# Head sums from a high and a low fp32r part in one layer kernel

## The edit

All three kinds of head sum take their input as two fp32r parts. ScalarE copies the fp32 tile into an fp32r tile (the high part), VectorE subtracts it from the fp32 tile (the low part), and TensorE runs two fp32r products with an fp32r copy of the block matrix, which is made once. The high and low parts lie in memory that is free at that time. The key sum moves from position 5 to 7 of its slab, the bonus sum from 4 to 7, the attention sum from 4 to 6; what uses the key norm moves one position later, and the scaling of q and k two.

```diff
+K_SUM_AT, KEYS_AT, BONUS_AT, FOX_SUM_AT = 7, 10, 7, 6
...
+    def pe_block_sum(high, low):
+        nc.tensor.matmul(aux[:], blocks_r[:], high, start=True, stop=False)
+        return nc.tensor.matmul(aux[:], blocks_r[:], low, start=False, stop=True)
...
-        if kind == 1 and kt == 5:
-            pe.wait_ge(S("k_square_ready"), f + 1)
+        if kind == 1 and kt == K_SUM_AT:
+            if isinstance(g, int) and f == 0:
+                pe.wait_ge(S("blocks_rounded"), 1)
+            pe.wait_ge(S("k_square_low_ready"), f + 1)
             pe.wait_ge(S("a_ready"), f + 1)
-            nc.tensor.matmul(aux[:], const(C_BLK), t1[:], start=True, stop=True).then_inc(S("k_sum_done"), 1)
-        if kind == 2 and kt == 4:
-            pe.wait_ge(S("rk_ready"), f + 1)
+            pe_block_sum(B_high[:, ft, :], t1_low[:]).then_inc(S("k_sum_done"), 1)
+        if kind == 2 and kt == BONUS_AT:
+            pe.wait_ge(S("rk_low_ready"), f + 1)
             pe.wait_ge(S("k_sum_ready"), f + 1)
-            nc.tensor.matmul(aux[:], const(C_BLK), t1[:], start=True, stop=True).then_inc(S("bonus_done"), 1)
+            pe_block_sum(bonus_high[:, ft, :], t1_low[:]).then_inc(S("bonus_done"), 1)
...
+        if 0 <= c < 4 and kt == FOX_SUM_AT:
+            pe.wait_ge(S("fox_square_low_ready"), 4 * g + c + 1)
...
-            nc.tensor.matmul(aux[:], const(C_BLK), t1[:], start=True, stop=True).then_inc(S("fox_sum_done"), 1)
+            pe_block_sum(t2_high[:], t1_low[:]).then_inc(S("fox_sum_done"), 1)
...
         if kind == 1 and kt == 1:
             act.wait_ge(S("k_mixed"), f + 1)
             nc.scalar.activation(t1[:], t2[:], ACT.Square, scale=gp_col(K_K)).then_inc(S("k_square_ready"), 1)
-        if kind == 1 and kt == 6:
+            act.wait_ge(S("k_square_ready"), f + 1)
+            nc.scalar.activation(B_high[:, ft, :], t1[:], ACT.Copy).then_inc(S("k_square_high_ready"), 1)
+        if kind == 1 and kt == K_SUM_AT + 1:
...
+        if kind == 2 and kt == 2:
+            act.wait_ge(S("rk_ready"), f + 1)
             if not (isinstance(g, int) and g == 0):
                 act.wait_ge(S("y_plus_bonus"), 2 * g)
+            nc.scalar.activation(bonus_high[:, ft, :], t1[:], ACT.Copy).then_inc(S("rk_high_ready"), 1)
+        if kind == 2 and kt == BONUS_AT + 1:
...
+            act.wait_ge(S("fox_square_ready"), 4 * g + c + 1)
+            nc.scalar.activation(t2_high[:], t1[:], ACT.Copy).then_inc(S("fox_square_high_ready"), 1)
-        if 0 <= c < 4 and kt == 5:
+        if 0 <= c < 4 and kt == FOX_SUM_AT + 1:
...
+    def low_part(high):
+        return nc.vector.tensor_tensor(t1_low[:], t1[:], high.bitcast(F32), ALU.subtract)
...
+        if kind == 1 and kt == 2:
+            dve.wait_ge(S("k_square_high_ready"), f + 1)
+            low_part(B_high[:, ft, :]).then_inc(S("k_square_low_ready"), 1)
+        if kind == 2 and kt == 3:
+            dve.wait_ge(S("rk_high_ready"), f + 1)
+            low_part(bonus_high[:, ft, :]).then_inc(S("rk_low_ready"), 1)
-        if kind == 1 and kt == 5:
+        if kind == 1 and kt == K_SUM_AT:
             dve.wait_ge(S("k_sum_done"), f + 1)
...
-        if kind == 1 and kt == 9:
+        if kind == 1 and kt == KEYS_AT:
...
-        if 0 <= c < 4 and kt == 6:
+        if 0 <= c < 4 and kt == 3:
+            dve.wait_ge(S("fox_square_high_ready"), 4 * g + c + 1)
+            low_part(t2_high[:]).then_inc(S("fox_square_low_ready"), 1)
+        if 0 <= c < 4 and kt == FOX_SUM_AT + 2:
```

More of the change, by code:

```diff
@@ L90 @@
 C_COL = C_I16 + SB * SB
+SIZES = {"low": (SEQ,), "high": (SEQ,), "high_pair": (2, SEQ)}
 PAR = {}
@@ L134, in layer, with rounded @@
     at = [(nc.sbuf_base + 63) // 64 * 64]
+    home = {}
+    def rounded(name, of):
+        return nc.alloc_sbuf_tensor_at(f"{name}_of_{of}", [P, *SIZES[name]], F32R, offset=home[of])
     def sb(name, shape, dt=F32):
@@ L138, in sb @@
         t = nc.alloc_sbuf_tensor_at(name, shape, dt, offset=at[0])
+        home[name] = at[0]
         at[0] += (size + 31) // 32 * 32
@@ L248, in layer @@
     small = sb("small", [P, 64])
+    blocks_r = sb("blocks_r", [P, P], F32R)
+    t1_low, t2_high = rounded("low", "t1"), rounded("high", "t2")
+    B_high, bonus_high = rounded("high_pair", "B_t"), rounded("high_pair", "bonus")
     psum = [nc.alloc_psum_tensor(f"bank{i}", [P, SEQ], F32) for i in range(8)]
@@ L392, in pe_fox_prep @@
     def pe_fox_prep(pe, s, kt, g):
-        if kt != 4 or s < 6:
-            return
-        if s == 6:
+        if s == 6 and kt == 4:
             yield from pe_values(pe, 2 * g + 1)
-            return
         c = s - 7
-        if c < 4:
-            pe.wait_ge(S("fox_square_ready"), 4 * g + c + 1)
+        if 0 <= c < 4 and kt == FOX_SUM_AT:
+            pe.wait_ge(S("fox_square_low_ready"), 4 * g + c + 1)
             if c == 0:
@@ L405, in pe_fox_prep @@
                 pe.wait_ge(S("fox_rstd_ready"), 4 * g + c)
-            nc.tensor.matmul(aux[:], const(C_BLK), t1[:], start=True, stop=True).then_inc(S("fox_sum_done"), 1)
-        else:
+            pe_block_sum(t2_high[:], t1_low[:]).then_inc(S("fox_sum_done"), 1)
+        if c == 4 and kt == 4:
             pe.wait_ge(S("fox_rstd_ready"), 4 * g + 4)
@@ L644, in act_rwkv_prep @@
             nc.scalar.activation(t1[:], t1[:], ACT.Exp, scale=-0.5, bias=cb(CB_KK)).then_inc(S("k_rnorm_ready"), 1)
-        if kind == 2 and kt == 5:
-            act.wait_ge(S("bonus_done"), f + 1)
+        if kind == 2 and kt == 2:
+            act.wait_ge(S("rk_ready"), f + 1)
             if not (isinstance(g, int) and g == 0):
                 act.wait_ge(S("y_plus_bonus"), 2 * g)
+            nc.scalar.activation(bonus_high[:, ft, :], t1[:], ACT.Copy).then_inc(S("rk_high_ready"), 1)
+        if kind == 2 and kt == BONUS_AT + 1:
+            act.wait_ge(S("bonus_done"), f + 1)
             nc.scalar.activation(bonus[:, ft, :], aux[:], ACT.Copy).then_inc(S("bonus_ready"), 1)
@@ L835, in dve_rwkv_prep @@
                                            op0=ALU.mult, op1=ALU.mult).then_inc(S("key_step"), 1)
-        if kind == 1 and kt == 10:
+        if kind == 1 and kt == KEYS_AT + 1:
             dve.wait_ge(S("key_step"), 6 * f + 2)
@@ L841, in dve_rwkv_prep @@
             nc.vector.tensor_tensor(B_t[:, ft, :], t1[:], pi_t[:], ALU.mult).then_inc(S("key_step"), 1)
-        if kind == 1 and kt == 11:
+        if kind == 1 and kt == KEYS_AT + 2:
             nc.vector.tensor_scalar(a_t[:], a_t[:], -1.0, gp_col(K_A), ALU.add, ALU.mult
@@ L848, in dve_rwkv_prep @@
                                            ).then_inc(S("key_step"), 1)
-        if kind == 1 and kt == 12:
+        if kind == 1 and kt == KEYS_AT + 3:
             dve.wait_ge(S("key_step"), 6 * f + 6)
@@ L1453, in _ @@
                 act_arrival_lora(act, n - 1)
+            act.wait_ge(S("consts_landed"), 32)
+            nc.scalar.activation(blocks_r[:], const(C_BLK), ACT.Copy).then_inc(S("blocks_rounded"), 1)
             def group(g, gp):
```

## The program it belongs to

```python
kk = heads(k * k_k)
kk = kk / jnp.maximum(jnp.linalg.norm(kk, axis=-1, keepdims=True), 1e-12)
...
bonus = jnp.sum(rh * kh * r_k, axis=-1, keepdims=True) * vh
...
q = rmsnorm(heads(q), q_norm_g)
k = rmsnorm(heads(k), k_norm_g)
```

## Where the time went without the edit

| | before |
|---|---|
| time, median of 3 runs | 2814.06 us (2809.74 to 2815.24) |
| profiled execution | 2801.76 us, span 2799.9 us, granted clock 0.994 |
| PE busy | 2716.4 us (97%) |
| DVE busy | 1151.8 us (41%) |
| ACT busy | 1010.6 us (36%) |
| PE busy in the 900 us from 60 to 960 us | 851.6 us |
| DVE busy there | 424.4 us |
| ACT busy there | 388.4 us |
| PE busy in the 1839 us from 960 to 2799 us | 1823.8 us |

### Profiler output for the unedited kernel

How to read it: one execution, slowest core, us unless ns; L and a number is a source line. 1 busy time by engine, 2 the same in 40 slices (tenths; PEclk the granted TensorE clock), 3 DMA queues, 4 the chain that set the end, 5 groups by cost and what they waited for, 6 DMA issues and landing times.

```text
span 2799.9 us, 41048 instructions
## 1 busy us (share of the span) xinstructions
PE 2716.4 (97%) x15562; PEld 2161.5 (77%) x15562; DVE 1151.8 (41%) x1693; ACT 1010.6 (36%) x1435; POOL 217.1 (8%) x348
## 2 busy tenths in 40 slices
PE   7999999999999999999999999999999999999998
PEld 5776766676666678888888888888888888888787
DVE  6642652553553443533333333333333333334443
ACT  5424533543534433533222333223332222234421
POOL 2000110110120110200000000000000000011300
PEclk9999999999999999999999999999999999999999
DMA  4221231222212333322233222332223322223232
GB/s 165 76 84 57 68 84 42 77 72 59 72 60 78 125 111 103 106 97 97 83 96 106 97 97 86 96 109 95 94 91 92 109 97 94 92 86 109 97 118 79
DMA packets 108120, 255.91 MB, mean 91 GB/s; under 512 B 35272, under 2 KB 37832, under 8 KB 108008
## 3 DMA queue, kind: packets, MB, share of 16 engines
q1 hardware_dynamic: 105904, 247.10, 27.8%
q0 software_dynamic: 2112, 7.34, 0.7%
HBM read 245.43 MB, written 8.98 MB: 91 GB/s over the span
## 4 chain that ended last, share of the span: by engine, by line
issue 59%; PE 29%; DVE 5%; ACT 4%; DMA 2%; SPq 1%; POOL 1%; DVEq 0%; POOLq 0%; ACTq 0%
PE bank L302 7%; PE bank L299 7%; PE bank L303 7%; PE bank L338 4%; PE bank L460 1%; PE bank L489 1%; ACT w_hi L287 1%; SPq L1209 1%; DVE w_lo L294 1%; PE bank L476 1%; DMA x_raw<-xT 1%; SPq L1223 0%; DVE acc_x L1591 0%; DMA solved_scratch<-solved 0%; PE bank L438 0%
## 5 line engine op out<-in xcount | busy, mean ns | idle before, releaser
L294 DVE TENSOR_TENSOR w_lo<-raw,w_hi 128x1024 fp32r<-128x1024 f32 (+1 forms) x484 | 544.1, 1127 | 945.6 <-ACT w_hi L287 940.7
L287 ACT ACTIVATE w_hi<-raw 128x1024 fp32r<-128x1024 f32 (+1 forms) x484 | 471.3, 975 | 989.8 <-PE bank L303 950.5
L299 PE MATMUL bank<-hn_hi,w_hi 128*128 128x512 f32 x1664 | 648.1, 389 | 0.0
L303 PE MATMUL bank<-hn_hi,w_lo 128*128 128x512 f32 x1664 | 647.3, 389 | 0.0
L302 PE MATMUL bank<-hn_lo,w_hi 128*128 128x512 f32 x1664 | 647.3, 389 | 0.0
L299 PE MATMUL bank<-in_hi,w_hi 128*128 128x512 f32 x1088 | 465.7, 428 | 48.5 <-DVE in_lo L1579 11.6
L302 PE MATMUL bank<-in_lo,w_hi 128*128 128x512 f32 x1088 | 442.7, 407 | 0.0
L303 PE MATMUL bank<-in_hi,w_lo 128*128 128x512 f32 x1088 | 428.5, 394 | 0.0
L303 PEld LDWEIGHTS bank<-hn_hi,w_lo 128*128 128x128 f32 x1664 | 312.4, 188 | 65.2
L302 PEld LDWEIGHTS bank<-hn_lo,w_hi 128*128 128x128 f32 x1664 | 312.4, 188 | 65.1 <-issue 0.5
L299 PEld LDWEIGHTS bank<-hn_hi,w_hi 128*128 128x128 f32 x1664 | 312.4, 188 | 65.1 <-issue 0.5
(11 more groups left out here) (233 smaller groups left out, 2104.3 us busy)
## 6 DMA issues: line engine op xcount, KB each, us to landing
raw<-w_gu SPq DMA_DIRECT2D x176, 512.0 KB, 3.4
raw<-w_mix SPq DMA_DIRECT2D x116, 512.0 KB, 3.6
raw<-w_down SPq DMA_DIRECT2D x64, 384.0 KB, 3.1
raw<-w_down SPq DMA_DIRECT2D x64, 320.0 KB, 2.8
raw<-ple_gate SPq DMA_DIRECT2D x32, 512.0 KB, 3.5
raw<-w_mix SPq DMA_DIRECT2D x28, 384.0 KB, 3.3
x_raw<-xT SPq DMA_DIRECT2D x4, 1024.0 KB, 11.9
h_t<-xT SPq DMA_DIRECT2D x4, 1024.0 KB, 6.0
```

The costliest lines, as they stand in the source:

```text
L287: nc.scalar.activation(w_hi[:, ring_slots(par2, half), 0:cols[half]], raw[:, half, 0:cols[half]], ACT.Copy).then_inc(hi_ready, 1)
L294: nc.vector.tensor_tensor(w_lo[:, s, 0:cols[half]], raw[:, half, 0:cols[half]], w_hi[:, s, 0:cols[half]].bitcast(F32), ALU.subtract).then_ ...
L299: nc.tensor.matmul(out, w_h, x_hi, start=start, stop=False, skip_group_check=True)
L303: return nc.tensor.matmul(out, w_l, x_hi, start=False, stop=stop, skip_group_check=True)
```

## A guess before measuring

The prediction took TensorE, with its nearly unbroken product stream, to bound the kernel where the change acts. It summed 14 + 5 - 6 - 3 = 10 us gained, giving 2804 us, range 2792 to 2814.

## Measured

New time over old: 1.0053, so slower.

| | before | after |
|---|---|---|
| time, median of 5 runs | 2809.74 us (2807.93 to 2815.24) | 2825.11 us (2820.70 to 2827.19) |
| ratio after / before | | 1.0053, 95% interval 1.0041 to 1.0066 |
| profiled execution | 2801.76 us, span 2799.9 us | 2820.70 us, span 2818.9 us |
| granted clock, whole span | 0.994 | 0.989 |
| PE busy | 2716.4 us | 2717.8 us |

The kernel became slower by 0.5%, 15.4 us. Both profiled executions were quick ones, that of before by 8.0 us against its median and that of after by 4.4, so the two spans differ by 19.0 us and not by 15.4.

A forecast was written before the change was run, and what follows sets the result against it.

The forecast's parts named there:

- About 14 us from cheaper sums: TensorE's 32 head sums: two fp32r products take about 0.5 us less each, at most 16 us, counted as 14.
- I expect the bonus waits to grow from 10 to about 16 us: TensorE at the bonus sum: input about 2.6 us later against 2.0 us of positions, key work slipping; 6 us lost.
- Since the key sum comes later: VectorE's key work ahead of the bonus input slips because the key sum comes later; no separate size given.
- Key and attention waits mostly go, 5 us: TensorE's waits for key (2.3 us) and attention (4.3 us) inputs mostly go, covered by two positions; 5 us gained.
- 3 us more in the recurrence: Recurrence of slabs 9 to 11: only there added copies and subtractions lie on TensorE's path; 3 us charged.
- The other side that the prediction named, 2825 us: Queues of VectorE and ScalarE slip: 22 us in bonus waits, 8 in recurrence lost, against 14+5 gained; slower: 0.09.

## Review

### Why the prediction was wrong

The prediction was 2804 us, 10 us faster than before; measured were 2825.1 us, 15.4 us slower than the 2809.7 us before.

**The main cause.** The split puts a ScalarE copy and a VectorE subtraction, each 128x512, into the one chain that TensorE already waited for: k, key sum, key work, evacuation, bonus input, bonus sum, nearly all of it in VectorE's program order. TensorE's wait for the bonus grew from 10.0 us in 5 waits to 29.5 us in 8, and its clock is granted at half behind six of them. The cheaper sums gave 12.8 us and the waits of all kinds took 17.9, which leaves some 10 of the 15.4 us for the clock. With the bonus sum moved to position 12 and nothing else changed, where its input is nearly always ready, these waits fell to 1.6 us and the kernel took 2796.9 instead of 2825.1 us, 28.3 us less and 0.4% below the kernel before. Undoing the bonus's split and place alone gave 2815.8 us, undoing the keys' alone 2812.1 us: both have a part.

Step by step:

- **"About 14 us from cheaper sums"** held, at 12.8 us. An undisturbed fp32 sum took 0.86 us of the stream and the two fp32r products 0.46; behind a wait it was 0.97 and 0.57. Either way 0.40 us is saved, 12.8 us in 32 sums. The prediction set the 0.97 of a sum behind a wait against an undisturbed 0.46, which made it 0.5.
- **"I expect the bonus waits to grow from 10 to about 16 us"** is the step that failed, by the slip of the key work. The prediction expected the bonus's low part 2.6 us later and TensorE at the bonus sum three positions or 2.0 us later, and so some 6 us more over the 8 sums; the slip from the keys it named without a price. The first part was right: input ready to low part took 2.5 us. But the split of the keys stands in the same chain one slab earlier. VectorE idles 1.45 us for the high copy of the keys, subtracts, and then has both weight subtractions back to back, so that it takes the key sum out 5.1 us behind k instead of 3.6. And the cheaper key sum brings TensorE 0.4 us earlier to the bonus sum. In the first group the wait so went from 1.95 to 4.20 us, and 1.8 us of the growth come from the keys: with the bonus sum wholly as before, but the keys split and their sum moved, it was 3.75 us; with the keys as before and only the bonus split and moved, 2.40 us. In the later groups three sums that had not waited now waited 2.49 us each, and the three others went from 2.0 to 4.55 us: there the bonus's own split took 4.2 us and not 2.5, as its copy stands behind attention's exponential on ScalarE. All eight together came to 29.5 us.
- **"Since the key sum comes later"**, the reason given for the slip, is not what set it here. With the key sum back at position 5, still split, its result was taken out 5.1 us behind k as well, and the kernel took 2824.8 us: VectorE's queue, with the wait for the copy and the low part in it, decides. Only with no split at all does the later position show by itself, as 0.4 us in the first group and 1.4 us at the three key sums in slab 1 of the later groups.
- **"Key and attention waits mostly go, 5 us"** was half right. The key waits went, 2.3 to 0 us. Those of attention grew from 4.3 to 7.2 us.
- **"3 us more in the recurrence"** did not come: waits for ScalarE's results there fell from 11.2 (U_t) to 6.8 us (bk_tok), and those for VectorE's state stayed at 6.6 and 6.9.
- **The clock was not in the sum at all.** In the two profiled executions the time lost at the half clock rose by 13.7 us up to 1000 us, about as much as all that the cheaper sums gave; by the medians it is about 10 us. Waits and cheaper sums alone would have made the kernel 5 us slower (17.9 - 12.8). The Trainium skill, "TensorE: Matmul & The Clock Gate", section "HAM oscillation — how this bites in real kernels", has it that idle gaps in TensorE cost clock behind them. The half clock behind six of the eight bonus waits agrees. It should have been priced as soon as waits of 2 us were forecast to grow.

The other side that the prediction named, 2825 us, came true in number and half in cause: 19.5 of its 22 us more in bonus waits, but the clock in place of the 8 us in the recurrence. The number has luck in it too, as it was a loss of 11 us on top of 2814.06 us, and the loss was 15.4 us from 2809.74.

The gain was also capped from another side. With the bonus sum at position 12 the same lateness of VectorE stood at attention's transposes, 15.5 us of waits up to 4.1 us each. And at these positions the kernel with no split at all took 2801.6 us, 7.8 us less than the kernel before, against 2796.9 us with the split: 4.7 us between them, not clear of noise, where the cheaper sums are worth 12.8. So a good part of what the best kernel gained is due to the positions and not to the split.

### What to carry to other kernels

Before moving a product to a later place to cover a longer preparation, follow the chain back beyond its own slab, and add up all that the change puts into it from where it begins. Cover is what the consumer comes later by from there, and cheaper work on the way takes from it. An operation added to an engine that is 41% busy is not free when it is inserted, with a wait for another engine, into the run of work that TensorE next waits for. Price waits on TensorE together with the clock behind them, here 10 to 14 us beside 17.9 us of waits, and if a wait vanishes look for where the same lateness appears next. And run the new positions without the new operations: here they alone gave 7.8 us.

### What the runs showed of the hardware

- The clock does not follow the length of one wait alone. Three waits of 2.49 us, alike in place in three groups, were followed by full clock twice (316 and 548 us) and by half clock once (from about 779 us):

```profile
318.00:320.00 2.00, 2.00 (x11) 1.46 (x10) 0.69 (x1) 1.11 (x3) 0.27 (x1) 1.00 0.69 215
...
550.00:552.00 2.00, 2.00 (x11) 1.41 (x10) 0.69 (x1) 1.04 (x3) 0.34 (x1) 1.00 0.67 221
...
780.00:782.00 2.00, 2.00 (x7) 0.78 (x5) 0.14 (x1) 0.00 (x0) 0.27 (x1) 0.50 0.66 209
```

- Between 60 and 1000 us all waits of 4.0 us and more, whether for the bonus, for attention or for a DMA, were followed by half clock. Below that both happened: in the kernel before a wait of 3.05 us (to 413.30) was followed by full clock and one of 1.84 us (to 437.65) by half clock. In the kernel with the key sum at position 5, still split, no wait there exceeded 3.3 us, and there were more half-clock stretches behind 60 us, 14 against 10 in the changed kernel, with a loss of 29.1 against 27.4 us in all. Why it was not less stays open.
- The granted clock of the profile does not show all of it. TensorE's first products in the kernel before come behind a wait of 11.6 us and stand 0.43 us apart until 15.6 us, the spacing of half clock, then 0.23, while the granted clock reads 1.00 throughout.
- An fp32 product of 128x128 by 128x512 stands in the trace as two instructions (x2) and took 0.86 us of the stream at full clock, an fp32r product 0.23 us.
